# Sample rows in four column groups of TensorE, their taps in the gate stage, five buffers for the turned conv output, first gate unit and last tile rearranged

**Profile.** How to read it: one execution, slowest core, us unless ns; L and a number is a source line. 1 busy time by engine, 2 the same in 40 slices (tenths; PEclk the granted TensorE clock), 3 DMA queues, 4 the chain that set the end, 5 groups by cost and what they waited for, 6 DMA issues and landing times.

```text
span 549.8 us, 8867 instructions; the slowest of 8 cores (540.1 to 549.8 us)
## 1 busy us (share of the span) xinstructions
PE 522.3 (95%) x3165; PEld 289.7 (53%) x3165; DVE 300.3 (55%) x626; ACT 178.7 (33%) x259; POOL 97.6 (18%) x123
## 2 busy tenths in 40 slices
PE   7799999999999999999999899995999999999993
PEld 3688546667677676555444344542554444444441
DVE  1545512214564778776789978773576233333332
ACT  3478632111111111252435441344761111111111
POOL 2013220034080340121213400010000000000000
PEclk9899999999999999999999999997999999999998
DMA  7996709745181540721105487099963544334431
GB/s 215 326 330 182 123 11 141 142 78 77 31 128 36 98 79 1 117 45 37 40 16 107 77 148 133 8 111 112 134 117 66 202 152 155 119 121 149 142 131 76
DMA packets 48958, 62.10 MB, mean 113 GB/s; under 512 B 35531, under 2 KB 35771, under 8 KB 48371
## 3 DMA queue, kind: packets, MB, share of 16 engines
q1 hardware_dynamic: 43139, 45.25, 32.5%
q0 software_dynamic: 5632, 16.25, 20.2%
q10 hardware_dynamic: 144, 0.03, 0.1%
HBM read 60.16 MB, written 11.13 MB: 130 GB/s over the span
## 4 chain that ended last, share of the span: by engine, by line
PE 87%; DMA 4%; DVE 3%; ACT 3%; issue 2%; POOL 0%; SPq 0%; DVEq 0%; POOLq 0%; ACTq 0%
PE pp L345 26%; PE pp L478 21%; PE pp L383 20%; PE pp L416 11%; PE pp L399 4%; DMA s_yt<-s_Y 2%; DMA s_xf<-x 2%; ACT s_sl L659 2%; PE pp L386 1%; PE pp L329 1%; PE pp L441 1%; DVE s_Y L874 1%; DVE s_ug L885 0%; ACT s_xT L565 0%; PE pp L451 0%
## 5 line engine op out<-in xcount | busy, mean ns | idle before, releaser
L345 PE MATMUL pp<-s_xT,s_ring 128*128 128x512 bf16 (+2 forms) x1088 | 179.3, 321 | 10.7 <-DVE s_ug L885 7.8
L345 PEld LDWEIGHTS pp<-s_xT,s_ring 128*128 128x128 bf16 x1088 | 93.7, 99 | 91.1 <-issue 16.4
L383 PE MATMUL pp<-s_ring,s_xT 128*128 128x512 bf16 x384 | 85.0, 379 | 0.0
L383 PEld LDWEIGHTS pp<-s_ring,s_xT 128*128 128x128 bf16 x384 | 54.7, 145 | 26.0 <-issue 0.4
L478 PE MATMUL pp<-s_WO,s_mixA 128*128 128x512 bf16 (+1 forms) x272 | 64.3, 379 | 0.0
L478 PE MATMUL pp<-s_WO,s_mixB 128*128 128x512 bf16 (+1 forms) x272 | 64.3, 379 | 0.0
L591 ACT ACTIVATE s_th<-pp 128x512 f32<-128x512 f32 x32 | 19.2, 599 | 108.2 <-PE pp L383 108.2
L807 DVE SCALAR_TENSOR_TENSOR s_X<-s_th,pp 128x256 bf16<-128x256 f32 x64 | 23.9, 415 | 55.6 <-ACT s_th L591 55.6
L675 ACT ACTIVATE s_yjunk<-s_yb 128x1024 bf16<-128x1024 f32 (+1 forms) x17 | 18.0, 1056 | 100.4 <-DVE s_yb L963 100.4
L478 PEld LDWEIGHTS pp<-s_WO,s_mixB 128*128 128x128 bf16 (+1 forms) x272 | 26.5, 97 | 32.2
L478 PEld LDWEIGHTS pp<-s_WO,s_mixA 128*128 128x128 bf16 (+1 forms) x272 | 26.2, 97 | 32.4 <-issue 0.9
(11 more groups left out here) (101 smaller groups left out, 504.7 us busy)
## 6 DMA issues: line engine op xcount, KB each, us to landing
s_xf<-x SPq DMA_DIRECT2D x16, 512.0 KB, 15.2
s_ring<-w_in POOLq DMA_DIRECT2D x16, 512.0 KB, 8.0
s_yb<-x SPq DMA_DIRECT2D x16, 512.0 KB, 4.3
y<-s_yb SPq DMA_DIRECT2D x16, 512.0 KB, 2.9
s_wst<-w_in SPq DMA_DIRECT2D x4, 1024.0 KB, 17.0
s_WO<-w_out POOLq DMA_DIRECT2D x8, 512.0 KB, 7.5
s_vW<-w_in POOLq DMA_DIRECT2D x4, 512.0 KB, 9.5
s_st<-st SPq DMA_DIRECT2D x4, 480.0 KB, 4.8
```

Of the source, the lines that this page charges most:

```text
L345: ins = pe.matmul(out=bk[:, j * 512:j * 512 + n], lhsT=ring[:, s, k, j * 128:(j + 1) * 128], rhs=xT[:, k, col:col + n], start=(k == 0), st ...
L383: ins = pe.matmul(out=bk[:, j * 512:(j + 1) * 512], lhsT=xT[:, k, 2 * u + j:SEQ:PH], rhs=w, start=(k == 0), stop=(k == 7))
```

**Old kernel.**

- time, median of 3 runs: 544.99 us (543.56 to 545.6)
- the profiled execution: 551.43 us, span of its slowest core (core 1) 549.8 us
- spans of cores 0 to 7: 541.7, 549.8, 541.3, 540.3, 540.1, 542.1, 541.3, 548.8 us
- mean granted TensorE clock: 0.986 to 0.994
- busy on core 1: TensorE 95%, weight loads 53%, VectorE 55%, ScalarE 33%, GpSimd 18%
- chain of waits that ended last: TensorE 87%, DMA 4%, VectorE 3%, ScalarE 3%, issue 2%

**Reference program.**

```python
def reference(x_prompt, x_sample, state_conv, norm_g, w_in, conv_w, conv_b, a_ln_g, a_ln_b,
              b_ln_g, b_ln_b, w_s, b_s, w_out, final_g):
...
def _layer(x, conv_buf, chunk_len, norm_g, w_in, conv_w, conv_b, a_ln_g, a_ln_b,
           b_ln_g, b_ln_b, w_s, b_s, w_out):
    n, t, _ = x.shape
    h = _rmsnorm(x, norm_g)
    z = h @ w_in
    a_val, a_gl, a_gate, b_u, b_v, b_gate = jnp.split(
        z, [W_A, 2 * W_A, 3 * W_A, 3 * W_A + W_B, 3 * W_A + 2 * W_B], axis=-1)
    a_in = a_val * jax.nn.sigmoid(a_gl)
    a_seq = jnp.concatenate([conv_buf, a_in], axis=1)
    a_conv = _depthwise_conv_valid(a_seq, conv_w, conv_b)
    a_out = jax.nn.silu(_layernorm(a_conv, a_ln_g, a_ln_b)) * jax.nn.silu(a_gate)
    new_buf = a_seq[:, -(CONV_WIDTH - 1):]
    vn = _layernorm(b_v, b_ln_g, b_ln_b)
    vc = vn.reshape(n, t // chunk_len, chunk_len, B_HEADS, B_HEAD_DIM)
    gated = _spatial_gate(vc, w_s, b_s).reshape(n, t, W_B)
    b_out = b_u * gated * jax.nn.silu(b_gate)
    y = x + jnp.concatenate([a_out, b_out], axis=-1) @ w_out
    return y, new_buf, b_v[:, -chunk_len:]
```

**Patch.**

- In the row-major stages the sample unit's matmuls are cut into four by weight columns, and the four results go to PSUM partitions 0, 32, 64 and 96, 16 rows each (convolution input: 4 x 128 columns instead of 512; v tile and output tile: 4 x 256 instead of 2 x 512). The samples' results, spread over the partitions, are copied out and gathered into 16 rows by four small DMAs each. The sample unit of v and of the output has its place on TensorE apart from its place on the other engines.
- The states are loaded and multiplied at the end of the gate stage, and the four groups of taps are summed in PSUM there; the last tap is added on GpSimd.
- Five buffers instead of three take the turned conv output, and the chunks, loads of w_out and the state loads stand elsewhere in their queues.
- The first spatial unit waits for 8 v tiles instead of 17.
- At the start gate unit (0, 0) comes before the second block of transposes, and the first weight cast before the fourth x tile's scaling.
- The last output tile is added, squared, scaled and stored in halves.

```diff
+V_PE = [0, 1, 2, 3, 4, 5, 6, 7, 8, 9, 16, 10, 15, 11, 12, 13, 14]
 V_ORDER = [0, 1, 2, 3, 4, 5, 6, 7, 8, 9, 10, 15, 16, 11, 12, 13, 14]
-O_ORDER = [0, 1, 2, 3, 4, 5, 6, 7, 16, 8, 9, 10, 11, 12, 13, 14, 15]
-
-
-
-CHUNKS = {(1, 3): 0, (3, 3): 1, (4, 1): 2, (4, 3): 3, (5, 1): 4, (5, 3): 5, (6, 1): 6, (6, 3): 7}
-
-TAPS = {(1, 2): 0, (2, 0): 1, (2, 2): 2, (3, 0): 3}
+O_PE = [0, 1, 2, 3, 4, 5, 6, 7, 16, 8, 9, 10, 11, 12, 13, 14, 15]
+O_ORDER = [0, 1, 2, 3, 4, 5, 6, 7, 8, 9, 16, 10, 11, 12, 13, 14, 15]
...
+CHUNKS = {(1, 2): 0, (2, 0): 1, (2, 3): 2, (3, 2): 3, (4, 1): 4, (5, 0): 5, (5, 3): 6, (6, 2): 7}
...
-G_ORDER = [(0, 0), (0, 1), (1, 0), (1, 1), (2, 0), (2, 1), (3, 0), (3, 1), (0, 2), (1, 2), (2, 2), (3, 2), (0, 3), (1, 3),
+G_ORDER = [(0, 0), (1, 0), (0, 1), (1, 1), (2, 0), (2, 1), (3, 0), (3, 1), (0, 2), (1, 2), (2, 2), (3, 2), (0, 3), (1, 3),
            (2, 3), (3, 3), (0, 4), (1, 4), (2, 4), (3, 4), (0, 5), (1, 5), (0, 6), (1, 6), (2, 5), (3, 5), (2, 6), (3, 6)]
...
+        yt2 = at("yt2", r5 + 28896, [128, 2, 8, 128], BF16)
...
+        YS = at("YS", r5 + 26720, [NS, D], BF16)
...
+        turned = [yt[:, 0], yt[:, 1], yt[:, 2], yt2[:, 0], yt2[:, 1]]
...
-                for j in range(2 if u < 8 else 1):
+                if u == 8:
                     for k in range(8):
                         w = ring[:, s:s + 2, k, :] if c2 else vW2[:, :, k, :]
-                        if u < 8:
-                            ins = pe.matmul(out=bk[:, j * 512:(j + 1) * 512], lhsT=xT[:, k, 2 * u + j:SEQ:PH], rhs=w,
-                                            start=(k == 0), stop=(k == 7))
-                        else:
-                            ins = pe.matmul(out=bk[0:NS, 0:512], lhsT=xT[:, k, SEQ:NTOK], rhs=w,
-                                            start=(k == 0), stop=(k == 7))
+                        for j in range(4):
+                            ins = pe.matmul(out=bk[32 * j:32 * j + NS, 0:128], lhsT=xT[:, k, SEQ:NTOK],
+                                            rhs=w[:, :, 64 * j:64 * j + 64], start=(k == 0), stop=(k == 7))
+                    ins.then_inc(pe_a, 1)
+                    return
+                for j in range(2):
+                    for k in range(8):
+                        w = ring[:, s:s + 2, k, :] if c2 else vW2[:, :, k, :]
+                        ins = pe.matmul(out=bk[:, j * 512:(j + 1) * 512], lhsT=xT[:, k, 2 * u + j:SEQ:PH], rhs=w,
+                                        start=(k == 0), stop=(k == 7))
                 ins.then_inc(pe_a, 1)
...
 
             def v_tile(n):
-                t = V_ORDER[n]
+                t = V_PE[n]
+                if t == 16:
+                    bk = pairs.take(pe, ("v", t), act_raw, 1)
+                    for k in range(8):
+                        for j in range(4):
+                            w = ring[:, 2 + j, k, :] if j < 2 else vW2[:, j - 2, k, :]
+                            ins = pe.matmul(out=bk[32 * j:32 * j + NS, 0:256], lhsT=xT[:, k, SEQ:NTOK], rhs=w,
+                                            start=(k == 0), stop=(k == 7))
+                    ins.then_inc(pe_v, 1)
+                    return
                 col, P = tile_of(t)
-                bk = pairs.take(pe, ("v", t), act_vh, n + 1)
+                bk = pairs.take(pe, ("v", t), act_vh, V_ORDER.index(t) + 1)
                 if n == 0:
...
             def spatial(h, j):
                 bk = pairs.take(pe, ("gt", h, j), dve_tm, h * 4 + 2 * j + 2)
-                if h == 0 and j == 0:
-                    pe.wait_ge(act_vh, 17)
+                if h == 0:
+                    pe.wait_ge(act_vh, (8, 17)[j])
                 for i in range(8):
                     ins = pe.matmul(out=bk[:, i * 128:(i + 1) * 128], lhsT=vhat[:, 8 * j + i, h * 128:(h + 1) * 128],
                                     rhs=wsT[:, h, :], start=True, stop=True, skip_group_check=True)
                 ins.then_inc(pe_gt, 1)
 
-            def sample_conv(g):
-                bk = pairs.take(pe, ("sc", g), dve_sc, g + 1)
-                pe.wait_ge(dve_pr, g + 1)
-                if g == 0:
-                    pe.wait_ge(pool_c, 5)
+            def sample_conv():
+                bk = pairs.take(pe, "sc", dve_sc, 1)
+                pe.wait_ge(dve_pr, 4)
+                pe.wait_ge(pool_c, 5)
                 for half in range(2):
-                    ins = pe.matmul(out=bk[0:NS, half * 512:(half + 1) * 512], lhsT=sel[0:120, g, :],
-                                    rhs=prod[:, half * 512:(half + 1) * 512], start=True, stop=True)
+                    for g in range(4):
+                        ins = pe.matmul(out=bk[0:NS, half * 512:(half + 1) * 512], lhsT=sel[0:120, g, :],
+                                        rhs=prod[:, g, half * 512:(half + 1) * 512], start=(g == 0), stop=(g == 3))
                 ins.then_inc(pe_sc, 1)
...
                 ins.then_inc(pe_yts, 1)
 
             def out_proj(n):
-                t = O_ORDER[n]
+                t = O_PE[n]
+                if t == 16:
+                    bk = pairs.take(pe, ("o", t), dve_os, 1)
+                    for k in range(16):
+                        m = mixA if k < 8 else mixB
+                        for j in range(4):
+                            ins = pe.matmul(out=bk[32 * j:32 * j + NS, 0:256], lhsT=m[:, k % 8, SEQ:NTOK],
+                                            rhs=WO[:, k, 256 * j:256 * j + 256], start=(k == 0), stop=(k == 15))
+                    ins.then_inc(pe_o, 1)
+                    return
                 col, P = tile_of(t)
-                bk = pairs.take(pe, ("o", t), dve_ya, n + 1)
+                bk = pairs.take(pe, ("o", t), dve_ya, O_ORDER.index(t) + 1)
...
+                    if n == 16 and half == 0:
+                        ins.then_inc(pe_oh, 1)
...
             pe.wait_ge(pool_c, 3)
-            warm(32)
+            warm(28)
             x_transposes(0)
-            warm(4)
+            warm(11)
+            gate(0, 0)
             x_transposes(1)
-            gate(0, 0)
+            gate(1, 0)
             gate(0, 1)
-            for s in (1, 2):
-                gate(s, 0)
-                gate(s, 1)
+            gate(1, 1)
+            gate(2, 0)
+            gate(2, 1)
...
             row_sums()
+            sample_conv()
...
             def v_raw(n):
-                t = V_ORDER[n]
                 act.wait_ge(dve_bn, 2 * n + 2)
+                act.activation(out=vraw[:], in_=pairs.of["v", 15][:], func=AF.Copy).then_inc(act_raw, 1)
+
+            def v_raw_sample():
+                act.wait_ge(pe_v, V_PE.index(16) + 1)
                 act.wait_ge(dve_x, x_count(3, 8))
                 act.wait_ge(d_csp, 256)
-                if t == 15:
-                    act.activation(out=vraw[:], in_=pairs.of["v", t][:], func=AF.Copy).then_inc(act_raw, 1)
-                else:
-                    act.activation(out=vrawS[:], in_=pairs.of["v", t][0:NS, :], func=AF.Copy).then_inc(act_raw, 1)
+                act.activation(out=vS4[:], in_=pairs.of["v", 16][:, 0:256], func=AF.Copy).then_inc(act_raw, 1)
 
             def v_norm(n):
                 t = V_ORDER[n]
...
+                act.activation(out=out, in_=pairs.of["v", t][:] if t < 16 else vrawS[:], func=AF.Identity, scale=vr[0:P, t:t + 1],
                                bias=vnb[0:P, t:t + 1]).then_inc(act_vh, 1)
...
+                act.wait_ge(d_yt[i % 5], 16 * (i // 5 + 1))
                 if i == 0:
-                    act.wait_ge(pe_vt, 1)
+                    act.wait_ge(pool_lt, 2)
                 if i >= 2:
                     act.wait_ge(dve_ma, i - 1)
                 act.activation(out=sl[:, i % 2, :].rearrange("p (b f) -> p b f", f=8),
-                               in_=yt[:, i % 3, :, :].rearrange("p f b -> p b f"), func=AF.Silu, scale=alg[:, c:c + 1],
+                               in_=turned[i % 5].rearrange("p f b -> p b f"), func=AF.Silu, scale=alg[:, c:c + 1],
                                bias=alb[:, c:c + 1]).then_inc(act_ln, 1)
 
...
                                    bias=alb[:, c:c + 1]).then_inc(act_lns, 1)
+
+            def y_square_last():
+
+                act.wait_ge(dve_yh, 1)
+                act.wait_ge(act_ys, 16)
+                act.activation(out=yjunk[:, 0:512], in_=yb[:, 0, 0:512], func=AF.Square,
+                               accum_out=ylast[:]).then_inc(act_yh, 1)
+                act.wait_ge(dve_ya, 17)
+                act.activation(out=yjunk[:, 512:1024], in_=yb[:, 0, 512:1024], func=AF.Square,
+                               accum_out=yss[:, 16:17]).then_inc(act_ys, 1)
 
             def y_square(n):
...
             x_out(0)
+            gate(0, 0)
             x_out(1)
-            gate(0, 0)
+            gate(1, 0)
             gate(0, 1)
...
+                if V_ORDER[n] == 15:
                     v_raw(n)
                 v_norm(n)
+                if V_ORDER[n] == 9:
+                    v_raw_sample()
                 if n == 1 or n == 2:
...
                 if u == 8:
```

(193 more changed lines are left out.)

14 lines of the change are left out of this document (2 added, 12 removed).

**After the run.** Faster: a run takes 2.7% less time than it did.

The changed kernel took 531.21 us (median of four runs, 530.64 to 534.72), the kernel before 545.3 us beside it; the ratio is 0.9729, 95% interval 0.9666 to 0.9793: faster by 14 us.

What follows compares the result with a forecast made beforehand. The prediction took TensorE to bound the kernel from the gate stage to the last tile; gains of 10 + 2 + 1.1 + 1 + 1 = 15 us lead from 545 to 530 us. It predicted 530.5 us, range 525 to 539.

Steps and rivals of the forecast that it cites:

- Samples: Convolution input, v and output: 16-row matmuls cost about 19 us; four column groups, overlapping imperfectly, take 10 us off.
- Late transposes: Heads: five buffers and no state loads between the transposes take most of the waits for turned conv output; 2 us off.
- Wait for the last v tile: TensorE's wait for the last v tile, 1.1 us, goes as well.
- Taps: Samples' convolution taps: moving them keeps their matmuls, so the gain is 0.
- Start: Start of the kernel: the earlier cast and gate unit are worth an estimated 1 us.
- End: Last output tile: half of the 1.24 us add and half of the square leave the end, 1 us.

**Why the prediction was right, and where it was wrong inside.**

The forecast was 530.5 us, and 531.21 us were measured. The main cause was named rightly: the 16-row sample units in four column groups. With the same small matmuls all put into one column group the kernel took 546.54 us, a ratio of 1.0002 to the kernel before, and its sample units took 18.2 us on TensorE; with the groups at work together they take 5.0 us. These 13.2 us are nearly all of the gain of 14, since TensorE is busy almost without a pause in the three stages concerned. That kernel has all the other parts of the change too. They moved its time by nothing that can be measured (ratio 0.9956 to 1.0047, so by 2.6 us either way at most) and its median core by 1 us, where the forecast had 5 us for them. So the sum was met partly by luck:

- *Samples, 10 us forecast: too little.* The forecast priced each small matmul at 0.033 us, the mean of the matmuls of the kernel before that stream 16 columns, and allowed for imperfect overlap. Those load 128 columns of weights each, the sample units 16. Measured are 0.55/32 = 0.017 us for 128 columns streamed and 0.98/32 = 0.031 us for 256, so 5.0 us in all. Before, the units took 4 x 1.82 us in the convolution and by the lengths of the stages 2.2 us more in v and 5.2 us more in the output than now: 12.5 us gained on the stages.
- *How well groups overlap.* One group against four: 1.88 to 0.55, 3.59 to 0.98 and 7.08 to 1.85 us, factors of 3.4, 3.7 and 3.8. The Trainium skill (TensorE: Matmul & The Clock Gate, Measured speedup vs the span model) gives 2.38 for three column tiles with 512 columns streamed; the factors here, with weight loads and shorter streams, go the same way.
- *Late transposes, 2 us forecast: the mechanism was right, the size is open.* Some DMA transposes of the conv output land late, up to 17 us after their issue before the change and up to 29 us with the new placement. Before, ScalarE waited for them on two of eight cores (5.5 and 10.7 us), the two slowest; in two profiles of the changed kernel it waited on none of 16 cores. With three buffers in the changed kernel it waited on seven of eight, the slowest core lay 5 to 12 us above the median core, and undisturbed executions took 536.7 to 542.2 us. So in the new placement the two further buffers keep the other gains. What placement and buffers gain together against the kernel before isn't settled. The slowest core's distance to the median core is 4.5 us before and 2.0 us in the changed kernel, in the middle of 20 and 8 executions, but with the same five buffers and placement and all sample matmuls in one column group it is 4.3 us over nine. There, as with the groups one after another, a landing of 29 us still made ScalarE wait on one core.
- *Wait for the last v tile, 1.1 us forecast: missed.* The step looked only at the wait it removed. The one for the last v tile went, and 1.5 us of waiting for VectorE's work on the samples' v came in its place. That wait had been hidden in the other: before, on core 3, VectorE ended that work at 288.8 us and TensorE went on at 288.9.
- *Taps, 0 forecast: the matmuls cancel, the rest doesn't.* Eight matmuls left the heads (about 0.6 us for each of four pairs, and a wait of 0.6) and 1.9 us came into the gate stage. But the heads became only 0.7 us shorter, because GpSimd's last tap had also moved, from head 1 into head 0, where it meets VectorE's normalisation of the convolution output. An operation of 0.17 us took 2.25 us there and a pair of 1.00 us took 3.09 us. TensorE then waited 1.8 and 0.8 us, and on 15 of the 16 cores of two profiles its granted clock fell towards half (0.50, that is 1.2 GHz, at the lowest) for 4 to 7 us, which cost about 1.8 us in the one profile and 3.0 us on a core of the other. With the last tap put back into head 1 (and the samples' statistics three and four units later) the changed kernel takes 527.26 us instead of 530.99 us, and with a last tap of 16 columns 525.2 us. The forecast never asked what the move put side by side. The kernel before already showed the hold-up in head 1, where an operation of 0.69 us took 2.65 us beside the tap, at a cost of 1.2 us of waiting and full clock.
- *Why VectorE is held up.* The Trainium skill (SBUF — State Buffer, Who interferes with whom) says: "A DVE instruction with two SBUF inputs contends with a GpSimd instruction that reads SBUF"; of the operations held up in head 0 one has two inputs in SBUF, and the trace agrees, as its 2.25 us end just after the 2.34 us of GpSimd's. The page says the same of operations in a mode with two ports, tensor_scalar among them, which fits the pair of 3.09 us; no run here shows its mode.
- *Start, 1 us forecast: about right.* Start and gate stage together went from 86.2 to 87.4 us with 1.9 us of taps new in them, so 0.7 us were gained. TensorE waits 2.8 us for the first two weight casts now (core 6), and VectorE stood idle for 0.3 and 1.5 us before them until their loads landed.
- *End, 1 us forecast: right for what it named, and too little in all.* From the last matmul to the end it was 8.9 us and is 7.0 us. Up to the start of the last scaling it was 3.8 us (core 1) and is 2.8 us (core 6): the halved add and square, 1.0 us as forecast. From there to the end it was 5.1 us and is 4.3 us: the store in halves, which the forecast left out.

On the stages of the median core the parts are 12.5 us for the samples, 1.9 for the end and 0.7 for the start, less 1.2 for the taps in the gate stage against the shorter heads. So 2.5 us too little for the samples and 0.9 us for the end made up for the heads, which were to gain 1.1 us beside the late transposes and lost 1.2. What remains up to the measured time is within the scatter of the slowest core.

**What to carry to other kernels.**

On a queue that TensorE bounds, a unit of 16 stationary columns is worth cutting by its streamed columns into four column groups, matmul by matmul in alternation: 3.4 to 3.8 times as fast here, and 1.2 to 1.6 times with the groups one after another. Price it by matmuls with weight loads of the same width. When a side task moves, look at what its engines' neighbours do in the new place: 5 us of GpSimd work cost 2.1 us in one head (527.26 less 525.2) and 5.8 us in another (530.99 less 525.2). Where the metric is the slowest of eight cores, buffers for a load whose landing scatters (3 to 29 us here) are judged by the slowest core over several executions; in the profile of a core that no late landing hits, buffers show no gain.

**What the runs showed of the hardware.**

- Column groups one after another still overlap. 32 matmuls in the order of eight per group took 1.24 us, in a single group 1.88 us, alternating 0.55 us; the timeline shows the last four matmuls of one group beside the first four of the next.
- The granted clock fell (0.57 of full over 3.8 us on core 2) after TensorE had idled 2.8 of 12 us, with no single wait over 1.9 us. It fell on seven of eight cores and stayed at full on the eighth with waits as long. With 1.5 of 6 us idle and the 12 us ahead busy throughout it stayed at full too.
- DMA transposes of one size landed 3.0 to 29.1 us after their issue. With five buffers ScalarE waited for one on 2 of 48 profiled cores.
- A GpSimd operation on 16 partitions (2.34 us) stretched a VectorE operation on 128 partitions from 0.17 to 2.25 us.
